# Attention's rotated score products in two 64-row halves of TensorE, two query tiles at a time

### What does this kernel compute?

```python
q = rms_norm(q, q_norm_g)
k = rms_norm(k, k_norm_g)
q = jnp.concatenate([q[..., :QK_NOPE], apply_rope(q[..., QK_NOPE:], pos)], axis=-1)
k = jnp.concatenate([k[..., :QK_NOPE], apply_rope(k[..., QK_NOPE:], pos)], axis=-1)
...
def one_block(qi):
    s = jnp.einsum('bhqd,bhkd->bhqk', qi, k).astype(jnp.float32) * scale
    p = jax.nn.softmax(s, axis=-1).astype(v.dtype)
    return jnp.einsum('bhqk,bhkd->bhqd', p, v)
```

### Which lines change?

The rotated products get 64 rows each. Key copies of both heads are stored in both halves of krT's rows, and the rotated queries of every second tile are stored in the other half of qrT's rows, so that two neighbouring query tiles of a head lie in different halves. Scores of two units go out together: two plain products, then rotated products that alternate between the halves, in chunks of 256 keys. They now come after the projection or transposes of an even unit, and wait for the exponential of that unit. ScalarE makes four copies for a batch of rotated keys instead of two, VectorE three for a batch of rotated queries instead of one, and two memsets of krT are gone.

```diff
+        ROWS = (slice(0, ROPE), slice(ROPE, P))
+        CHUNK = 256
...
-                    if n >= 3:
-                        pe.wait_ge(s_ex, n - 2)
-                    nc.tensor.matmul(ps[:, bank, 0:S], qT[:, x, h, t * P:(t + 1) * P], kT[:, x, h, c0:c0 + S], start=True, stop=False)
-                    nc.tensor.matmul(ps[:, bank, 0:S], qrT[:, x, t * P:(t + 1) * P], krT[:, h, c0:c0 + S],
-                                     start=False, stop=True).then_inc(s_sc, 1)
+                    if n >= 2:
+                        pe.wait_ge(s_ex, n - 1)
+                    for o in range(2):
+                        nc.tensor.matmul(ps[:, score_bank(n + o), 0:S], qT[:, x, h, (t + o) * P:(t + o + 1) * P], kT[:, x, h, c0:c0 + S],
+                                         start=True, stop=False)
+                    for at in range(0, S, CHUNK):
+                        for o in range(2):
+                            rows = ROWS[h ^ o]
+                            last = nc.tensor.matmul(ps[:, score_bank(n + o), at:at + CHUNK], qrT[rows, x, (t + o) * P:(t + o + 1) * P],
+                                                    krT[rows, h, c0 + at:c0 + at + CHUNK], start=False, stop=(at + CHUNK == S))
+                            if at + CHUNK == S:
+                                last.then_inc(s_sc, 1)
...
-                    if u == 0:
-                        scores(n + 1)
-                        if n:
-                            values(n - 1)
-                    if u < NU - 2:
-                        scores(n + 2)
+                    if u == 0 and n:
+                        values(n - 1)
                     if i + 1 == HP:
                         first_qkv(3 * u, 3 * u + 3)
...
+                    if u % 2 == 0 and u < NU - 2:
+                        scores(n + 2)
                     if u == NU - 1 and i + 1 < HP:
                         scores(n + 1)
                     probs_t(n)
...
-                st.done(nc.vector.memset(krT[ROPE:P, 0, :], 0.0))
-                st.done(nc.vector.memset(krT[0:ROPE, 1, :], 0.0))
...
-                        nc.vector.tensor_copy(qrT[:, i % 2, cols], ps[:, turn_bank(i, b), 0:3 * P]).then_inc(s_tv, 1)
+                        by_tile = lambda v: v.rearrange("p (t q) -> p t q", q=P)
+                        turned, stored = by_tile(ps[:, turn_bank(i, b), 0:3 * P]), by_tile(qrT[:, i % 2, cols])
+                        same, other = (slice(0, 3, 2), slice(1, 2)) if half == 0 else (slice(1, 2), slice(0, 3, 2))
+                        for src, dst in (ROWS, reversed(ROWS)):
+                            nc.vector.tensor_copy(stored[dst, other], turned[src, other])
+                        nc.vector.tensor_copy(stored[:, same], turned[:, same]).then_inc(s_tv, 1)
...
-                        nc.scalar.copy(krT[0:ROPE, 0, cols], ps[0:ROPE, turn_bank(i, b), 0:3 * P])
-                        nc.scalar.copy(krT[ROPE:P, 1, cols], ps[ROPE:P, turn_bank(i, b), 0:3 * P]).then_inc(s_ta, 1)
+                        for head, src in enumerate(ROWS):
+                            for dst in ROWS:
+                                last = nc.scalar.copy(krT[dst, head, cols], ps[src, turn_bank(i, b), 0:3 * P])
+                        last.then_inc(s_ta, 1)
```

More of the change, by code:

```diff
@@ L899, in scores @@
                     c0, S = SEGS[s][0] * P, (SEGS[s][1] - SEGS[s][0]) * P
-                    bank, x = score_bank(n), i % 2
+                    x = i % 2
                     if n % NU == 0:
```

### What does the profiler show before the change?

How to read it: one execution, slowest core, us unless ns; L and a number is a source line. 1 busy time by engine, 2 the same in 40 slices (tenths; PEclk the granted TensorE clock), 3 DMA queues, 4 the chain that set the end, 5 groups by cost and what they waited for, 6 DMA issues and landing times. The chain is left out here.

```text
span 2823.9 us, 53304 instructions
## 1 busy us (share of the span) xinstructions
PE 2694.3 (95%) x18775; PEld 1316.3 (47%) x18775; DVE 976.2 (35%) x2089; ACT 623.7 (22%) x1862; POOL 593.8 (21%) x969
## 2 busy tenths in 40 slices
PE   8999999999999999999798999999999999999997
PEld 4544455555676676676563455332323232232222
DVE  1135454431375374375654235311111111111100
ACT  4100355420322422423410111311111111111100
POOL 1445111102322422322610000211211111111111
PEclk9999999999999999999999999999999999999999
DMA  7664200020211210210516448799999999999996
GB/s 251 220 216 143 70 30 30 23 92 30 75 50 34 75 57 28 75 32 23 198 65 266 159 139 342 311 411 410 407 406 405 404 407 402 407 404 401 401 412 233
DMA packets 170387, 603.44 MB, mean 214 GB/s; under 512 B 16527, under 2 KB 81895, under 8 KB 116455
## 3 DMA queue, kind: packets, MB, share of 16 engines
q1 hardware_dynamic: 163175, 587.08, 53.7%
q0 software_dynamic: 6912, 12.59, 2.6%
HBM read 553.65 MB, written 45.98 MB: 212 GB/s over the span
## 5 line engine op out<-in xcount | busy, mean ns | idle before, releaser
L2774 PE MATMUL psum<-wbuf 128*32 128x512 f32 x2976 | 333.6, 605 | 25.4 <-issue 23.7
L1468 PE MATMUL psum<-xT,wbuf 128*128 128x512 f32 x720 | 336.8, 606 | 0.3 <-PEq L831 0.3
L2774 PE MATMUL psum<-x,wbuf 128*32 128x512 f32 x3024 | 330.2, 592 | 0.0
L718 POOL COPY wbuf<-xT 128x16 f32 x533 | 114.9, 215 | 789.3 <-issue 481.1
L2774 PEld LDWEIGHTS psum<-wbuf 128*32 128x32 f32 x2976 | 100.1, 112 | 253.7 <-issue 253.7
L718 DVE COPY wbuf<-xT 128x16 f32 x500 | 94.3, 190 | 340.5 <-issue 339.6
L2774 PEld LDWEIGHTS psum<-x,wbuf 128*32 128x32 f32 x3024 | 100.9, 110 | 223.5 <-issue 223.5
L1468 PEld LDWEIGHTS psum<-xT,wbuf 128*128 128x128 f32 x720 | 132.2, 192 | 129.8 <-issue 124.3
L718 ACT COPY wbuf<-xT 128x16 f32 x503 | 111.4, 222 | 292.2 <-issue 289.2
L2791 PE MATMUL psum<-x,hT 128*32 128x512 f32 x1584 | 172.9, 592 | 0.0
L1471 PE MATMUL psum<-xT,wbuf 128*128 128x256 f32 x736 | 167.1, 381 | 0.0
(11 more groups left out here) (334 smaller groups left out, 3366.3 us busy)
## 6 DMA issues: line engine op xcount, KB each, us to landing
x<-in_w_down SPq DMA_DIRECT2D x66, 1024.0 KB, 13.2
wbuf<-in_w_gate SPq DMA_DIRECT2D x65, 1024.0 KB, 9.8
wbuf<-in_w_up SPq DMA_DIRECT2D x65, 1024.0 KB, 16.5
x<-in_w_gate SPq DMA_DIRECT2D x63, 1024.0 KB, 10.0
x<-in_w_up SPq DMA_DIRECT2D x63, 1024.0 KB, 15.5
wbuf<-in_w_down SPq DMA_DIRECT2D x62, 1024.0 KB, 12.9
wbuf<-in_w_in SPq DMA_DIRECT2D x16, 2048.0 KB, 8.8
wbuf<-weight_sums SPq DMA_DIRECT2D x16, 2048.0 KB, 9.1
```

Of the source, the lines that this page charges most:

```text
L718: last = copy(k.xeT[:, half, :, t:t + 1], k.mixT[:, :, cols][:, :, bass.ds(r, 1)])
L1468: last = nc.tensor.matmul(ps[:, b, 0:SS_], wg[:, m % 2, d, h * P:(h + 1) * P], k.xT[:, d, SP_:T], start=(d == 0), stop=(d == KD - 1))
L2774: last = nc.tensor.matmul(ps[32 * j:32 * j + 32, g, :].rearrange("p (x c r) -> p x c r", x=2, r=32), xeT[:, half, q, 32 * g:32 * g + 32], ...
```

### How long did it take before?

| what | value |
|---|---|
| median of 3 runs | 2830.08 us (2827.91 to 2832.47) |
| the profiled execution | 2825.92 us, span 2823.9 us |
| TensorE busy over the span | 2694.3 us (95%) |
| from 364 to 600 us (the scores): TensorE, ScalarE, VectorE busy | 226.0, 118.4, 111.1 us of 236 |
| granted TensorE clock there / over the span | 1.00 / 0.985 |

### What was expected?

TensorE was taken to set the pace where scores are made. Gains of 13 and 1.7 us less costs of 9 and 2 us gave about 4 us faster: 2826 us, 8 times in 10 between 2818 and 2836.

### Faster or slower?

Slower: a run takes 0.92% more time than it did.

The changed kernel takes 2857.15 us (median of 4 runs, 2853.24 to 2860.9) against 2831.27 us before: it is slower, by a ratio of 1.0092 with a 95% interval of 1.0074 to 1.011, which is 21 to 31 us. The profiled execution has a span of 2851.5 us against 2823.9, 27.6 us more.

A forecast was written before the change was run, and what follows sets the result against it.

The forecast's parts named there:

- 13 us for two halves of TensorE's rows running at once: Rotated score products in attention: 34 us of TensorE time, 17 us saved if halves overlap fully, 13 us with loads and joints.
- what is saved should mostly arrive at the end: Where scores are made, TensorE is busy 226 of 236 us, so its savings should mostly show in the final time.
- The two memsets' 1.7 us: Memsets leave the path where TensorE waits 2.68 us for VectorE's first copy: 1.7 us gained.
- the price, "9 us in all": Extra ScalarE and VectorE copies delay TensorE 2.5 us in each of three pairs and 1.5 us at the start.
- 2 us for saved products that only lengthen the waits for probabilities: In units 6 to 9, where TensorE waits for probabilities, saved products only lengthen waits: 2 us lost.
- The way named for a slower outcome, halves that do not run at once: Weight loads or chunks serialise the rotated products' halves, leaving only the price: 2839 us; slower by over 0.2% had chance 0.15.

### Why was the prediction wrong?

The main cause of the measured outcome: the change makes TensorE wait at the end of each pair of heads, mostly because the duplicated rotated keys and queries take ScalarE and VectorE longer to store, and behind many of these waits TensorE's clock drops to half. The longer stores alone, put into the kernel before, made it 20.7 us slower; the change without them was 8.0 us slower than the kernel before, the whole change 25.9. In attention the changed kernel lost 14.9 us to more idle time and about 19 us to the lower clock, and gained 12 us by the products; that is the 21.6 us by which attention grew. (The clock's share is an estimate: busy time grew by 6.7 us although the products saved 12. The granted clock, 0.94 of 325 us against 0.99 of 303, gives some 16 us.)

- That the two halves overlap was foreseen, and the gain in TensorE's time sized well. The prediction counted 13 us for two halves of TensorE's rows running at once, and the trace shows 12: the two tiles' rotated products hold TensorE for 1.06 us instead of 1.72. The Trainium skill lists such products in "TensorE: Matmul & The Clock Gate", section "Why this matters for your kernels", with a gain of 3.07 times for four tiles of 32 rows; two tiles of 64 rows, in chunks, gained 1.6 times here. The prediction also held that what is saved should mostly arrive at the end, and this is not shown: with the new order and the old stores, kernels with 128-row and with 64-row products took 2838.23 and 2835.35 us, 2.9 us apart.
- The two memsets' 1.7 us came too: the wait at the start of attention went from 2.68 to 0.94 us.
- The step that failed is the price, "9 us in all". The waits in it were about right: with the stores lengthened alone, TensorE's idle time in attention grew by 8.6 us. What the step left out is that TensorE did not come back from these waits at full speed. In that same run its unchanged work took 9.8 us longer, at a granted clock of 0.96 instead of 0.99, so the stores cost 18.4 us there. The prediction read the price from the length of the copies, and put none on the work behind the wait.
- A second term was missed. The prediction counted 2 us for saved products that only lengthen the waits for probabilities, 7.8 us in all, which it placed in the middle of a pair; only three of 1.0 us stand there, and three of 1.3 us at the pair's last unit. It did not ask what the old order had hidden. Before, two score products stood in front of a batch of transposes that waits for ScalarE; the new order puts them behind it, and a wait of 2.17 us opens in each of three pairs. The new order alone, with the old stores and the old 128-row products, cost 10.9 us in the median (5 to 16 us over its eight runs) and 11.8 us in the attention of a traced run near the upper end.
- The way named for a slower outcome, halves that do not run at once, did not happen. 2839 us was foreseen for it; the kernel took 2857 with halves that do overlap.
- That the clock is a cause and not only a companion is shown by filling the waits with products that nobody reads while the stores release TensorE as late as before: attention shrank from 325.0 to 312.3 us although TensorE had more to do, and the kernel was 15.6 us slower than the kernel before instead of 25.9.

What stays open: the effects of order and stores do not simply add up. From the kernel before's 303.4 us, the stores' 18.4 and the order's 11.8 less the products' 12 and the memsets' 1.7 give some 320 us, and the changed kernel has 325.0. Each of these numbers is of one traced run, and runs of one kernel differ by up to 11 us with the granted clock (the new order alone: 2832.51 us at 0.985, 2843.74 us at 0.981), so the five us were not isolated. Why the clock falls behind one wait and not behind another of the same length stays open too. The 3.7 us of the expert stage and the 1.8 us ahead of it were not pursued.

### What carries over to other kernels?

A shorter TensorE product is worth its time only while TensorE has something to do next; when it needs extra copies on another engine, look up who waits for those copies, and in which order the queue reaches that wait. A new wait costs more than its length when the granted clock falls behind it: read the clock in short windows and compare the duration of the same instruction before and behind the wait. Keep in front of a wait the independent work that stands there, and when a stage changes that the edit does not touch, compare its windows with a kernel in which only the program's length differs.

### What did the runs show of the hardware that was not expected?

- Short waits close together lowered TensorE's clock. Waits of 1.30, 1.41 and 0.91 us within six us were followed by projections at half speed (5.46 instead of 2.82 us); with 0.29, 0.44 and 0.30 us at the same place of the second pair the kernel before kept its full clock (1.00). A longer wait by itself need not do it: with the new order alone, a wait of 2.45 us in the first pair left the granted clock at 1.00, and one of 2.44 us in the third was followed by 0.79 and 0.93 in two windows of six us.
- The place of a loop in TensorE's program can matter more than an edit of its work: 50 tiny products ahead of it, some 3 us of work, lengthened the stage with an unchanged loop from 1027.0 to 1052.1 us, in one run. Idle time between its instructions grew by 9 us (from 42.9 to 51.9, length less busy time) and busy time by 16 us, at a granted clock of 0.97 instead of 0.99. The Trainium skill says in "Runtime: NRT & Kernel Launch", section "Instruction fetch mechanics", that a taken branch to code not at hand makes the engine wait for a fetch; the one idle stretch of 4.0 us at each return of the loop fits that. That the second stretch is a fetch as well is argued from the 13 records that run between the two in both kernels that have it, and not shown.
